# Sparse attention: copies of the transposed exponentials split between ScalarE and VectorE by key block

## The edit

The copies out of banks 4 and 5 are divided by the block's number within its job: even blocks (0, 2) stay on ScalarE, odd ones (1, 3) go to VectorE. The semaphore for "copied" becomes one for each engine, and TensorE waits for that of the block's engine. VectorE takes the copy of block x of job f right behind the bias of block x of job e, so that its sequence of one job is bias 0, bias 1, copy 1, bias 2, bias 3, copy 3, then the maximum.

```diff
-        s_dt, s_dc, s_dav = sem("p_transposed", 4), sem("pT_ready", 1), sem("pT_applied", 2)
+        s_dt, s_dav = sem("p_transposed", 4), sem("pT_applied", 2)
+        s_dca, s_dcv = sem("even_pT_ready"), sem("odd_pT_ready")
...
+        def copied(l, i):
+            if DUNITS[i][1] % 2:
+                return s_dcv, at(s_dcv, l * ODD[NDU] + ODD[i + 1])
+            return s_dca, at(s_dca, l * (NDU - ODD[NDU]) + i + 1 - ODD[i + 1])
...  (TensorE)
-                        pe.wait_ge(s_dc, at(s_dc, U0 + i))
+                        if U0 + i > 0:
+                            pe.wait_ge(*(copied(l, i - 1) if i > 0 else copied(l - 1, NDU - 1)))
...
-                        pe.wait_ge(s_dc, at(s_dc, U0 + i + 1))
+                        pe.wait_ge(*copied(l, i))
...  (ScalarE)
-                    for x in range(DFIRST[f + 1] - DFIRST[f]):
+                    for x in range(0, DFIRST[f + 1] - DFIRST[f], 2):
...
-                        nc.scalar.copy(pT[i % 2][:, :, 0:w], psum[...]...).then_inc(s_dc, 1)
+                        nc.scalar.copy(pT[i % 2][:, :, 0:w], psum[...]...).then_inc(s_dca, 1)
...  (VectorE)
-                    for i in range(DFIRST[e], DFIRST[e + 1]):
-                        x = i - DFIRST[e]
+                for x in range(max(len(ks), len(js))):
+                    if x < len(ks):
+                        i = DFIRST[e] + x
                         w = width(t, x)
                         dve.wait_ge(s_dz, at(s_dz, U0 + i + 1))
                         for g in range(2):
                             nc.vector.tensor_tensor_reduce(...).then_inc(s_db, 1)
+                    if x < len(js) and x % 2:
+                        i = DFIRST[f] + x
+                        w = width(DJOBS[f][0], x)
+                        dve.wait_ge(s_dt, at(s_dt, U0 + i + 1))
+                        dve.wait_ge(s_dav, at(s_dav, U0 + i - 1))
+                        nc.vector.tensor_copy(pT[i % 2][:, :, 0:w], psum[...]...).then_inc(s_dcv, 1)
+                if e < NDJ:
+                    x = DFIRST[e + 1] - DFIRST[e] - 1
                     dve.wait_ge(s_db, at(s_db, 2 * (U0 + DFIRST[e + 1])))
                     nc.vector.reduce_max(nm[e % 2], mx[e % 2][:, :, 0:x + 1], AX_X).then_inc(s_dm, 1)
```

More of the change, by code:

```diff
@@ L1138, in build @@
         s_dr, s_dn = sem("sum_inverted", 4), sem("p_normalised", 8)
-        s_dt, s_dc, s_dav = sem("p_transposed", 4), sem("pT_ready", 1), sem("pT_applied", 2)
+        s_dt, s_dav = sem("p_transposed", 4), sem("pT_applied", 2)
+        s_dca, s_dcv = sem("even_pT_ready"), sem("odd_pT_ready")
         s_dy = sem("sparse_y_gated", 2)
         DL = 3
+        ODD = [0]
+        for e, k in DUNITS:
+            ODD.append(ODD[-1] + k % 2)
+        def copied(l, i):
+            if DUNITS[i][1] % 2:
+                return s_dcv, at(s_dcv, l * ODD[NDU] + ODD[i + 1])
+            return s_dca, at(s_dca, l * (NDU - ODD[NDU]) + i + 1 - ODD[i + 1])
         def sparse_sync(sp, l):
@@ L1220, in sparse_scalar @@
                         act.wait_ge(s_dav, at(s_dav, U0 + i - 1))
-                        nc.scalar.copy(pT[i % 2][:, :, 0:w], psum[:, 4 * FREE:6 * FREE].rearrange("p (h k) -> p h k", h=2)[:, :, 0:w]).then_inc(s_dc, 1)
+                        nc.scalar.copy(pT[i % 2][:, :, 0:w], psum[:, 4 * FREE:6 * FREE].rearrange("p (h k) -> p h k", h=2)[:, :, 0:w]).then_inc(s_dca, 1)
                 if e < NDJ:
@@ L1244, in sparse_vector @@
                     dve.wait_ge(s_de, at(s_de, 2 * (J0 + e - 1)))
-                    for i in range(DFIRST[e], DFIRST[e + 1]):
-                        x = i - DFIRST[e]
+                f = e - DL
+                ks = DUNITS[DFIRST[e]:DFIRST[e + 1]] if e < NDJ else []
+                js = DUNITS[DFIRST[f]:DFIRST[f + 1]] if 0 <= f < NDJ else []
+                for x in range(max(len(ks), len(js))):
+                    if x < len(ks):
+                        i = DFIRST[e] + x
                         w = width(t, x)
@@ L1252, in sparse_vector @@
                                                            1.0, OUT_OF_REACH, ALU.add, ALU.max, accum_out=mx[e % 2][:, g, x:x + 1]).then_inc(s_db, 1)
+                    if x < len(js) and x % 2:
[3 more added lines that the diff above has]
+                        dve.wait_ge(s_dav, at(s_dav, U0 + i - 1))
+                        nc.vector.tensor_copy(pT[i % 2][:, :, 0:w], psum[:, 4 * FREE:6 * FREE].rearrange("p (h k) -> p h k", h=2)[:, :, 0:w]).then_inc(s_dcv, 1)
+                if e < NDJ:
+                    x = DFIRST[e + 1] - DFIRST[e] - 1
                     dve.wait_ge(s_db, at(s_db, 2 * (U0 + DFIRST[e + 1])))
```

## The program it belongs to

```python
    logits = jnp.einsum('bqgrd,bqkgd->bqgrk', qg, kg).astype(jnp.float32) * HEAD_DIM ** -0.5
    logits = jnp.where(valid[:, :, None, None, :], logits, -jnp.inf)
    p = jax.nn.softmax(logits, axis=-1)
    o = jnp.einsum('bqgrk,bqkgd->bqgrd', p.astype(v.dtype), vg)
```

## The kernel as it stood

| what | value |
| --- | --- |
| time, median of 3 runs | 6349.15 us (6343.95 to 6374.12) |
| profiled execution: own time / span | 6376.35 us / 6374.6 us |
| PE (TensorE) busy | 5495.6 us (86%) |
| DVE (VectorE) busy | 3512.0 us (55%) |
| ACT (ScalarE) busy | 1751.2 us (27%) |
| POOL (GpSimd) busy | 1294.3 us (20%) |
| L1192, transposes, PE, x1632 | 235.4 us, 285 ns each, idle before 57.6 us |
| L1250, bias and maximum, DVE, x480 | 274.2 us, 609 ns each, idle before 369.4 us |

### Its profile

One profiled execution on the slowest core, in us unless ns is written; L12 is line 12 of the kernel. 1 busy time (PEld: TensorE's weight loads), 2 busy tenths in 40 slices (PEclk: granted clock), 3 DMA queues, 4 the chain that ended last, 5 costly groups with the idle time before them and its releaser, 6 DMA issues. The chain is left out here.

```text
span 6374.6 us, 74836 instructions
## 1 busy us (share of the span) xinstructions
PE 5495.6 (86%) x25296; PEld 3071.8 (48%) x25296; DVE 3512.0 (55%) x6079; ACT 1751.2 (27%) x2999; POOL 1294.3 (20%) x1213
## 2 busy tenths in 40 slices
PE   7987899995867986998989878999958689869989
PEld 4431445642544555664444314456425455556644
DVE  2551899970996541222425518999719965412234
ACT  2541101101534651220024411011005346512200
POOL 3210045100111870000032100451001118700000
PEclk9985899997988996878988858999979889969789
DMA  1001201112101004443210012011121010044432
GB/s 57 20 9 23 81 21 45 63 46 73 42 17 44 31 6 149 149 154 100 100 59 20 9 23 81 21 47 62 47 73 43 17 44 31 6 149 157 146 109 93
DMA packets 357207, 392.89 MB, mean 62 GB/s; under 512 B 115057, under 2 KB 278892, under 8 KB 353164
## 3 DMA queue, kind: packets, MB, share of 16 engines
q1 hardware_dynamic: 338444, 384.54, 19.3%
q10 hardware_dynamic: 18432, 4.20, 0.3%
HBM read 298.77 MB, written 89.93 MB: 61 GB/s over the span
## 5 line engine op out<-in xcount | busy, mean ns | idle before, releaser
L863 DVE TENSOR_SCALAR_CACHE_REDUCE arena<-arena 128x384 uint8<-128x384 f32 (+14 forms) x960 | 1404.6, 1534 | 6.9 <-DVE arena L892 0.5
L761 PE MATMUL banks<-arena 128*128 128x512 f32 x2176 | 936.7, 592 | 0.0
L764 PE MATMUL banks<-arena 128*128 128x384 f32 (+3 forms) x2336 | 723.8, 466 | 32.2 <-DMA arena<-in_w_in 32.2
L1103 DVE TENSOR_TENSOR_SCAN arena<-arena 128x129 f32<-128x129 f32 (+3 forms) x480 | 516.9, 1123 | 417.6 <-POOL arena L1051 372.5
L761 PEld LDWEIGHTS banks<-arena 128*128 128x128 f32 x2176 | 410.3, 189 | 522.0 <-issue 522.0
L1235 POOL TENSOR_SCALAR arena<-arena 128x128 f32<-128x128 f32 (+15 forms) x192 | 578.1, 3023 | 211.7 <-DVE arena L1261 211.7
L764 PEld LDWEIGHTS banks<-arena 128*128 128x128 f32 (+1 forms) x2336 | 420.1, 184 | 299.5 <-issue 63.4
L1611 PE MATMUL banks<-arena 128*128 128x512 f32 (+1 forms) x1088 | 472.5, 597 | 50.0 <-DMA arena<-in_w_out 50.0
L1250 DVE CUSTOM_DVE_ANT_0 arena<-banks,arena 128x512 f32<-128x512 f32 (+3 forms) x480 | 274.2, 609 | 369.4 <-PE banks L1182 350.4
L320 PE MATMUL banks<-arena 64*128 64x512 f32 (+3 forms) x1216 | 423.8, 611 | 23.0 <-ACT arena L366 17.6
L384 DVE SCALAR_TENSOR_TENSOR arena<-arena 128x512 f32<-128x512 f32 (+3 forms) x532 | 401.1, 754 | 56.3 <-DVE arena L384 1.1
(11 more groups left out here) (184 smaller groups left out, 6517.4 us busy)
## 6 DMA issues: line engine op xcount, KB each, us to landing
arena<-in_cache_sb_kv SPq DMA_DIRECT2D x256, 384.0 KB
arena<-in_cache_dsa_kv SPq DMA_DIRECT2D x256, 128.0 KB
arena<-in_x_prompt SPq DMA_DIRECT2D x32, 512.0 KB, 4.4
arena<-mixT SPq DMA_DIRECT2D x32, 512.0 KB, 4.0
arena<-xs SPq DMA_DIRECT2D x32, 512.0 KB, 4.4
arena<-in_w_in SPq DMA_DIRECT2D x8, 1536.0 KB, 7.3
out<-arena SPq DMA_DIRECT2D x64, 192.0 KB, 1.9
mixT<-arena SPq DMA_DIRECT2D x40, 256.0 KB, 2.2
```

The source lines that it names most:

```text
L761: m = nc.tensor.matmul(bank[i % 4][:, :], W2[c % 2][:, k, j * P:(j + 1) * P], xT[:, k, t * FREE:(t + 1) * FREE], start=(k == 0), stop=(k = ...
L764: m = nc.tensor.matmul(bank[i % 4][0:rows_of(t), 0:WD[name]], xT[:, k, t * P:t * P + rows_of(t)], W2[c % 2][:, k, 0:WD[name]], start=(k == ...
L863: nc.vector.tensor_scalar(out[0:r, 0:v.shape[-1]], v, thr[0:r, t:t + 1], 0.0, ALU.is_ge, ALU.add, accum_out=cnt[0:r, t:t + 1]).then_inc(s_ ...
L1103: nc.vector.tensor_tensor_scan(stay[n % 3][:, h, a:FREE + 1][:, ::-1], k, k, first, ALU.mult, ALU.min).then_inc(s_bs1, 1)
```

## Timing with the edit

The edit hardly moved the run time (+0.47%).

| | before | after |
| --- | --- | --- |
| median, first set | 6353.12 us (8 runs, 6338.84 to 6374.12) | 6389.91 us (8 runs, 6369.53 to 6393.39) |
| ratio to the runs before | | 1.0047, 95% interval 1.0027 to 1.0067 |
| profiled execution: own time / span | 6376.35 / 6374.6 us | 6393.39 / 6391.6 us |
| DVE busy / ACT busy | 3512.0 / 1751.2 us | 3603.4 / 1670.5 us |
| sparse attention, first matmul to last gate, layer 1 / 2 | 373.36 / 377.50 us | 378.80 / 378.78 us |

The account below looks back on a forecast made before the run. The prediction took TensorE as the stage's busiest engine, with a loop through VectorE's maximum and ScalarE's copy 0 closing over four-block jobs. Per layer 6.1 plus 1.8 us, twice 7.9, made 16 us on 6349: 6365 us, range 6345 to 6388.

Parts of the forecast that it names:

- the end of a loop: Four-block jobs: TensorE's 1.25 us wait for ScalarE's copy 0 closes a chain from last bias through maximum, exponentials and transposes.
- the copy of block 1 in three- and four-block jobs: On VectorE it was to hide behind an application and a logits block, as before, in four-block jobs; three-block jobs unchanged.
- 1.0 ns a column: VectorE's estimated copy rate: 0.42, 0.68 and 0.94 us for copies of 256, 512 and 768 columns.
- The term of nine four-block jobs: Copy 3 on VectorE stands between last bias and maximum in nine jobs of a layer, three of each width: 6.1 us.
- The two-block term: Copy 1 on VectorE outlasts TensorE's first 16 applications: 0.35 us at worst, estimated 0.2 us over nine jobs, 1.8 us.
- three-block jobs change nothing: Sparse attention: three-block jobs, like one-block jobs, were to add no time.
- The way to the other side: If ScalarE's own queue holds exponentials more often, they start about 0.6 us earlier in 18 jobs; time near 6338 us.
- Within 0.5%: Whole kernel: time changes by at most 0.5% either way, chance 0.82; faster beyond that 0.04, slower 0.14.
- the sum: Sparse attention: four-block 6.1 us plus two-block 1.8 us, 7.9 us a layer, 16 us slower over two layers.

## Looking back

### Why the prediction was right on the direction and where its sizes were off

The main cause, shown: the copy of a job's last block, once it stands on VectorE ahead of the maximum, delays the exponentials in nine four-block jobs of a layer and TensorE's last application in three two-block jobs. It makes sparse attention 5.4 us longer in each layer, 10.9 us in both; the stretches of jobs were the same to 0.01 us in three profiles of the changed kernel. With that copy alone put back on ScalarE the stretches of two-, three- and four-block jobs took as long as before, and the kernel was at 1.0007 of its time (0.999 to 1.0023).

- The prediction held that TensorE's wait for ScalarE's first copy is the end of a loop (last bias, maximum, exponentials, first copy, transposes). That was right. With the last copy on VectorE but issued behind the maximum, the twelve four-block jobs fell from 148.96 us to 144.70, their time before, although TensorE then waited 0.54 us for that copy.
- It held that the copy of block 1 in three- and four-block jobs costs nothing. That was right: with only those copies on VectorE the stretches agreed with before to 0.02 us. They take 1.22 us there against about 1.0 on ScalarE, behind an application and a logits block. The prediction's 1.0 ns a column was about right: 0.69 us for 512 columns and 0.95 for 768. The Trainium skill, "VectorE: DVE Perf Modes", section "Why PSUM operands drop a tier", says that float32 work with a PSUM operand gets none of VectorE's faster modes. The traces agree as far as they go: the copies take 1.04 ns for each further column (0.42 us at 256, 1.22 at 1024), the same as the biases, which read a second operand.
- The term of nine four-block jobs was too large: 6.1 us predicted in a layer, 4.27 measured. A job lost 0.21, 0.47 or 0.74 us, each 0.21 less than its copy takes (0.42, 0.69, 0.95). The step that failed is the one that added the whole duration of the copy to the chain. The maximum had never followed the bias at once: VectorE first reads out the bias's accumulator. In a job of before that read-out starts at 2338.68 us and the maximum at 2338.80:

```profile
2338.68 0.09 DVE L1250 DVE_READ_ACCUMULATOR2_ANT arena<- 128x1 f32 x1
2338.80 0.16 DVE L1254 TENSOR_REDUCE arena<-arena 128x2 f32<-128x8 f32 x1
```

The copy starts together with that read-out (both at 2342.15 in a job of after), so it fills these 0.12 us, and the maximum begins 0.09 us ahead of the copy's recorded end (2342.75 against 2342.84): 0.69 less both is 0.48.
- The two-block term, 0.2 us in each of nine jobs or 1.8 us, came near to the 1.57 us of its stretch by luck. Six of the nine jobs, with copies of 256 and 512 columns, lost nothing on TensorE; the three with 768 columns lost 0.41 us each, more than the 0.35 that the prediction called the worst, and 1.23 us together. The rest of the 1.57 is the maximum standing 0.34 us later in its job. The first three-block job gives that back, so "three-block jobs change nothing" was right for TensorE.
- The way to the other side, exponentials held by ScalarE's own queue and started earlier, did not occur. In the first layer of before the exponentials began 0.40 to 0.42 us behind the start of the maximum in all 18 jobs that the change gave a copy ahead of the maximum, and 0.38 to 0.39 us after: the queue had held them by 0.04 us at most. Taking copies off ScalarE lengthened its idle time ahead of the exponentials, from 54.3 to 147.8 us over both layers.

The time: predicted 6365 us with 6345 to 6388; the first set's median was 6389.91, 2 us above the range, and its ratio of 1.0047 on the 6349.15 us known at the time of the prediction gives 6379. "Within 0.5%" was the outcome held likeliest, and by that ratio it came, though narrowly: the interval reaches 1.0067. What no term of the sum had was the spread behind the stage. Three sets of runs put the change at 30, 20 and 10 us (ratios 1.0047, 1.0032, 1.0016), of which 11 are traced, where the sum had 16. The rest is not settled, and that the sum lies amid these three is no proof of its terms. Attention of the samples, the stage that follows, took between 452.8 and 483.2 us in the traces by how much of it TensorE was granted at its lower clock, and 452.8 to 470.4 us in two profiles of one kernel. It averaged 465 us over the six layers traced of the changed kernel and 460 over the ten of all the others, too close for such a spread. A delay of some 1.6 us a layer at the end of sparse attention gave 1.0007 (0.999 to 1.0024), which leaves open whether a later start by 5 us costs more than itself. With the copy behind the maximum the stage ended 12 us late in each layer, and the whole was 27 us (17 to 37) above before, near the 25 traced; this speaks against it, without excluding it.

### What to carry to other kernels

Work moved from one in-order engine to another is judged by what stands behind it in the new queue, not by how idle that engine is: VectorE had 55% of its time busy, and yet a copy of 0.42 to 0.95 us ahead of a small maximum lengthened the nine four-block jobs that had one by 0.21 to 0.74 us each, while a longer copy (1.22 us) in the middle of a job cost nothing. Where an engine shows a new wait, move the awaited work later before believing that wait: with the copy issued behind the maximum, the wait of TensorE's weight load for it grew from 0.38 to 0.78 us in a four-block job and the job became shorter, because the wait that closes the loop gave it back. Where no such wait follows, the same move costs: it lengthened the first three-block jobs of a layer and the one behind them by 9.6 us. For differences of a few tenths of a per cent, compare one event per job in the traces, whose stretches repeated to 0.01 us at full clock, and not the whole times, whose run-to-run spread was 24 to 61 us. Take that event on the engine that sets the pace: VectorE's maximum put 0.34 us into the wrong row here.

### What the runs showed of the hardware

TensorE's granted clock in attention of the samples alternates between full (2.4 GHz) and half (1.2 GHz) in each run, in another pattern each time. That stage keeps TensorE busy for 93 to 94% of its time and still was granted only 0.75 to 0.80 of full speed on average; one layer's stage of the same code ranged from 452.8 us (0.80) to 483.2 us (0.75). These two extremes, from the second profile of before and from the kernel with the last copy back on ScalarE, windows view (window, length, busy us of PE, PEld, DVE, ACT and POOL, granted clock, DMA):

```profile
5625.20:6078.00 452.80, 421.75 (x2200) 307.14 (x2200) 106.94 (x342) 104.85 (x208) 0.00 (x0) 0.80 0.44 137
5631.10:6114.30 483.20, 454.72 (x2200) 343.96 (x2200) 106.95 (x342) 105.65 (x208) 0.00 (x0) 0.75 0.41 128
```

Busy time is the same on VectorE and within 0.8 us on ScalarE; on TensorE it is 33 us more in the longer one, for the same 2200 matmuls.

A float32 copy out of PSUM took longer on VectorE than on ScalarE at every width seen here: 0.42 against 0.37 us for 128x256, 1.22 against 1.01 us for 128x1024.
